# Two expert products of the dense stage done in the middle of the gate build

## The diff under test

The gate build's loop of 15 rounds (the first round is written out ahead of it) is cut in two. Between rounds 7 and 8 of the 16, TensorE waits for the activations and does `up` for chunks 0 and 1. In the first group of the dense stage the two are left out; everything else keeps its order. No other engine's program is changed.

```diff
-                    gates_of(0, True)
-                    with pe.Fori(1, PASS // (4 * GD)) as i:
-                        gates_of(i, False)
-                    end(f"gbuild{l}{b0}")
-
-
                     cbase = ps_ * PK
-                    sbase = sum(split_rows(m) for m in range(l)) * PK
 
                     def up(i, c, sl):
...
+                    gates_of(0, True)
+                    with pe.Fori(1, PASS // (8 * GD)) as i:
+                        gates_of(i, False)
+
+                    pe.wait_ge(s["h_in"], 16 * (ps_ + 1))
+                    up(0, 0, 0)
+                    up(0, 1, 1)
+                    with pe.Fori(PASS // (8 * GD), PASS // (4 * GD)) as i:
+                        gates_of(i, False)
+                    end(f"gbuild{l}{b0}")
+
+
+                    sbase = sum(split_rows(m) for m in range(l)) * PK
+
...
                     def group(i, first, last):
                         for sl in range(SLOTS):
-                            if sl < SLOTS - 1:
+                            if first and sl == 0:
+                                pass
+                            elif sl < SLOTS - 1:
                                 up(i, sl + 1, sl + 1)
                             elif not last:
                                 up(i + 1, 0, 0)
                             down(i, sl, sl, first and sl == 0, last and sl == SLOTS - 1)
 
-                    pe.wait_ge(s["h_in"], 16 * (ps_ + 1))
-                    up(0, 0, 0)
                     group(0, True, False)
```

## The program it belongs to

```python
def peer_ffn(h, wq, subkeys, u_tab, v_tab):
    # per block of 128 tokens: 8 heads, 16 of 16384 experts each
    q = (hb @ wq).reshape(PEER_BLOCK, PEER_HEADS, 2, PEER_DK // 2)
    s = jnp.einsum('thpd,hpnd->thpn', q, subkeys).astype(jnp.float32)
    ...
    g = jax.nn.softmax(best_s, axis=-1)
    a = jax.nn.gelu(jnp.einsum('td,thkd->thk', hb, u_tab[idx]).astype(jnp.float32), approximate=False)
    return jnp.einsum('thk,thkd->td', (g * a).astype(hb.dtype), v_tab[idx])
```

## Baseline

| what | value |
|---|---|
| median of 3 runs | 4898.85 us (4898.61 to 4905.48) |
| the profiled execution | 4899.87 us, span 4898.2 us |
| PE busy | 4547.8 us (93%) |
| DVE, ACT, POOL busy | 64%, 31%, 38% |
| mean granted TensorE clock | 0.975 |
| gate build, layer 0 | L1331 from 1813.3 us; dense stage from 1923.3 us |
| gate build, layer 1 | L1331 until 4075.4 us; dense stage from 4077.3 us |

### Profiler output for the unedited kernel

One profiled execution on the slowest core, in us unless ns is written; L12 is line 12 of the kernel. 1 busy time (PEld: TensorE's weight loads), 2 busy tenths in 40 slices (PEclk: granted clock), 3 DMA queues, 4 the chain that ended last, 5 costly groups with the idle time before them and its releaser, 6 DMA issues.

```text
span 4898.2 us, 75651 instructions
## 1 busy us (share of the span) xinstructions
PE 4547.8 (93%) x25798; PEld 3840.6 (78%) x25798; DVE 3130.4 (64%) x6247; ACT 1531.8 (31%) x2757; POOL 1838.3 (38%) x1918
## 2 busy tenths in 40 slices
PE   8889889999999987999999978899999978999997
PEld 5659778999989975666666665788899977888886
DVE  2673654767558866666666647555675775777777
ACT  2232431544422234000000033333263454232322
POOL 1110220000257767777776301122000045766742
PEclk9999999999999999999999997999999999999999
DMA  4331122656659982999999832212465734999997
GB/s 162 104 121 52 39 70 108 208 190 213 202 201 400 388 310 93 385 391 387 393 403 397 313 117 78 70 62 68 155 211 172 228 119 147 364 358 356 363 356 260
DMA packets 316699, 1103.74 MB, mean 225 GB/s; under 512 B 59392, under 2 KB 108672, under 8 KB 267872
## 3 DMA queue, kind: packets, MB, share of 16 engines
q1 hardware_dynamic: 165024, 648.09, 37.2%
q0 software_dynamic: 151488, 453.35, 24.7%
HBM read 1037.13 MB, written 62.03 MB: 224 GB/s over the span
## 4 chain that ended last, share of the span: by engine, by line
PE 75%; DVE 6%; POOL 6%; issue 6%; ACT 3%; DMA 2%; POOLq 1%; ACTq 0%; DVEq 0%; PEldq 0%; SPq 0%
PE PS L1352 18%; PE PS L1277 16%; PE PS L1361 9%; PE PS L1376 7%; PE PS L1222 6%; POOL arena L671 4%; PE PS L939 3%; PE PS L937 3%; PE PS L1180 3%; PE PS L1259 2%; PE PS L1019 2%; PE PS L998 1%; DMA arena<-in_experts,arena 1%; PE PS L1076 1%; POOL arena L677 1%
## 5 line engine op out<-in xcount | busy, mean ns | idle before, releaser
L671 POOL DMA_INDIRECT arena<-hx,arena x768 | 823.6, 1072 | 603.0 <-POOLq L406 331.2
L1277 PE MATMUL PS<-hS,wS 128*128 128x256 f32 x7680 | 960.4, 286 | 31.8 <-ACT wS L1684 21.0
L1277 PEld LDWEIGHTS PS<-hS,wS 128*128 128x128 f32 x7680 | 940.5, 193 | 42.1 <-issue 18.6
L1352 PE MATMUL PS<-hS,ring 128*128 128x256 f32 x4096 | 927.5, 380 | 10.2 <-POOLq L406 10.2
L1352 PEld LDWEIGHTS PS<-hS,ring 128*128 128x128 f32 x4096 | 778.9, 190 | 173.9 <-issue 60.3
L2485 DVE SCALAR_TENSOR_TENSOR PS<-arena,PS 128x1024 f32<-128x1024 f32 x462 | 593.4, 1284 | 97.8 <-DMA arena<-in_experts,arena 84.9
L677 POOL DMA_INDIRECT arena<-in_experts,arena x465 | 461.4, 992 | 331.3 <-DVE PS L2485 217.1
L2515 DVE TENSOR_TENSOR wS<-ring,wS 128x1024 fp32r<-128x1024 f32 x320 | 391.7, 1224 | 295.7 <-ACT wS L1684 241.0
L1361 PE MATMUL PS<-ring,arena 128*128 128x512 f32 x1024 | 460.3, 592 | 0.4 <-DVE arena L2652 0.4
L1802 ACT ACTIVATE arena<-PS 128x256 f32<-128x256 f32 x256 | 98.2, 384 | 1134.7 <-PE PS L1352 1134.7
L2485 DVE SCALAR_TENSOR_TENSOR PS<-spare,arena,PS 128x1024 f32<-128x1024 f32 x300 | 386.0, 1287 | 103.3 <-DMA spare<-in_experts,arena 87.6
(11 more groups left out here) (331 smaller groups left out, 6422.5 us busy)
## 6 DMA issues: line engine op xcount, KB each, us to landing
ring<-in_experts SPq DMA_DIRECT2D x256, 1024.0 KB
ring<-in_experts SPq DMA_DIRECT2D x384, 512.0 KB
ring<-in_wcat SPq DMA_DIRECT2D x80, 1024.0 KB
hx<-arena SPq DMA_DIRECT2D x384, 128.0 KB
ring<-in_wq SPq DMA_DIRECT2D x40, 1024.0 KB
arena<-in_rpb POOLq DMA_DIRECT2D x96, 128.0 KB, 2.6
arena<-hx,arena POOLq DMA_INDIRECT x768, 6.6
arena<-xs POOLq DMA_DIRECT2D x20, 512.0 KB, 7.9
```

The lines of the kernel that those rows point to most:

```text
L671: pool.indirect_dma_start(out=aX[n][:, k:k + 1], out_offset=None, in_=src, in_offset=bass.IndirectOffsetOnAxis(ap=at[:, k:k + 1], axis=0)) ...
L1277: mm = pe.matmul(bank[6 + c % 2][:, 0:PASS], u[:, k, :], hS[:, h, k, :], start=(part == 0 and k == 0), stop=(part == 2 and k == KD - 1))
L1352: mm = pe.matmul(bank[c % 2][:, 0:PASS], u[:, k, :], hS[:, 0, k, :].bitcast(F32), start=(k == 0), stop=(k == KD - 1))
```

## Timing with the edit

The edit hardly moved the run time (+0.11%).

The changed kernel takes 4903.4 us (median) against 4898.8 us before: a ratio of 1.0011 (95% interval 1.0007 to 1.0016), which is 3.4 to 7.8 us slower. The profiled execution took 4908.3 us, its span is 4906.6 us. It started layer 0's gate build 6.3 us late and the stretch between the layers was 5.6 us short, both in work that the change doesn't touch; so single traces are compared by stretches here, not by spans.

The account below looks back on a forecast made before the run. The prediction took TensorE to bound the kernel nearly everywhere, except in two stretches the change acts on. It summed 4898.9 + 2.4 (layer 1) - 1.4 (layer 0) = 4900 us, range 4893 to 4906 us.

Parts of the forecast that it names:

- The stopped loop: Gate stretch: two expert products of 3.45 us each, less 1.1 us of TensorE idle time, cost 5.8 us.
- The start of layer 1's dense stage: First down product must wait about 3.8 us for value split, gelu, gating and gate split; 3.4 us are given back.
- 2.4 us for layer 1: Layer 1's net loss: gate stretch ends 5.8 us later, dense stage's start gives back 3.4 us.
- GpSimd's late arrival: Layer 0, ahead of the dense stage: TensorE idles 8.56 us waiting for GpSimd's queue, so the 5.8 us are hidden.
- a gathered row: Layer 0's dense stage: VectorE waits 3.91 us for such a row before gating a chunk, so TensorE comes early and waits.
- 1.4 of the 9.20 us: Layer 0's dense stage: 9.20 us of products leave the start, but only 1.4 us are counted as gain.
- The prediction's strongest way to slower: Ring's loads, some 7 us earlier, delay layer 0's rows 4 us; layer 1 recovers nothing: 4910 us; slower chance 0.09.

## Review

### Why the prediction held, and where it missed

The prediction said 4900 us (4893 to 4906), no change that counts. Measured were 4903.4 us against 4898.8, a ratio of 1.0011 (1.0007 to 1.0016): inside the range and within 0.2%, but slower, by an interval that lies wholly above 1, and with a sum whose two layers were both off, in the same direction. The range held because it was wide enough for both.

**The main cause.** The largest part of the loss is layer 1's: the gate build is stopped for 5.7 us, and taking the two products away from the start of the dense stage gives back only 3.4 us, of which slow products behind the new wait take 2.9 us again. From its first gate product to its second down product the kernel before takes 115.4 to 116.0 us in five traces with layer 1 as it was, and 119.9 to 120.3 us in three traces with the change. With the change in layer 1 alone the kernel was 1.0012 (1.0003 to 1.0021) of before. Between the first traces of the kernel before and the changed one the stretch grew by 4.4 us. Layer 0's dense stage added 2.1 us. The 4.4 us are made of (product times by the chain, which counts each from the end of the one ahead):

- +5.7 us: the gate build stops while TensorE does the two products (105.8 us from the first to the last pair of groups, before 100.1).
- -0.8 us: before, the meeting of the engines came 1.0 us after ScalarE's last copy, because GpSimd's queue was last; now it comes 0.2 us after it. The prediction had no such term. In a second trace of the kernel before GpSimd was not late either; there the 0.8 us is missing and the stretch took 115.4 us, so that the loss against it is 4.9 us.
- -3.4 us: the first down product starts 3.7 us after the meeting, no longer 7.2 us.
- +2.9 us: that product takes 5.46 us in place of 2.75, and the next up product 3.71 in place of 3.45.

**The stopped loop, predicted 5.8 us, was right (5.7).** The prediction argued that ScalarE could not work ahead. The trace shows it idle for 6.45 us and VectorE for 5.84 us during the products, and TensorE's own 1.12 us of idle time is back at once. With the two products added in the gate build and also kept at the start, the gate build grew by 5.8 us and the stretch to the second down product by 4.9 us. TensorE's idle time in that loop was a share of a round trip, not free room in which work disappears.

**The start of layer 1's dense stage, predicted 3.8 us to the first down product, was right (3.7).** Its value split, gelu, gating and gate split stood hidden behind the two products before.

**Missed: what TensorE's clock costs after the new wait.** The prediction counted 2.4 us for layer 1, with the first down product at its old duration. TensorE now stands idle 4.54 us before it, and in the 5.4 us after that the granted clock is 0.50, the lower level of 1.2 GHz. This is the term of 2.9 us that was left out. When the idle time was filled with an unused product, with the start of the down product left where it was, that product took 3.0 us at clock 1.00 and the stretch shrank by 2.9 us. The Trainium skill, page "TensorE: Matmul & The Clock Gate", section "HAM oscillation — how this bites in real kernels", describes the same pattern in a kernel that waits for transfers: each stretch of matmuls behind such a wait starts cold. The traces here agree with it at 4.54 us and at 5.1 us of idle time, and before the change too, at 8.56 us: there the two products took 9.04 us in place of 6.9.

**Missed: layer 0 gives back everything, not all but 1.4 us.** The prediction said that GpSimd's late arrival hides the two products in layer 0's gate build, and that a gathered row stops TensorE soon after, so that 1.4 of the 9.20 us are won; it gave no working for the 1.4. The gate build did hide its part: the meeting there comes 110.3 to 113.3 us after GpSimd's first gather in all traces, changed or not, without order. Also right was what would stop TensorE, a gathered row that VectorE must add before it can gate the next chunk. But it stopped one down product earlier than I said: the third one waited 5.15 us and started 22.8 us after the meeting, as before. VectorE's first row moved forward by only 0.9 us, because it waits for gates that GpSimd loads after the meeting, and the row that TensorE waited for was issued 13.0 us after the meeting and took 8.10 us to land. Again a low clock followed the wait, 0.58: the third product took 6.34 us in place of 3.60. The stage became 2.1 us longer with both layers changed and 0.9 us with layer 0 alone, where a gain of 1.4 us had been forecast. With the rows planned from the fifth chunk on the third product didn't wait, and the change then shortened this stage by 7.8 us (880.3 against 888.1 us).

The prediction's strongest way to slower did not come in the traces: ahead of layer 0's dense stage TensorE still stood 4.8 us until the meeting, and layer 1 did recover 3.4 us. Whether the ring's earlier loads delay the rows by less than that was not tested.

**What stays open.** The sum of both layers by the first two traces is 6.5 us, the medians give 4.6 us. Stretches that no change touches wander from trace to trace by up to 10 us, so the whole time can't be closed to a microsecond. The changed kernel with unused products put into TensorE's new idle times had both layers restored in its trace to within 1.5 us of before, yet its time was 1.0010 (1.0001 to 1.0018) of before, so filling the idle times did not make the whole kernel measurably faster. The lower end of that interval is 0.5 us; whether something else rides on it was not settled. The kernel with only its gate loop cut in two and no product moved, 1.0006 (0.9997 to 1.0015), shows no certain cost of another program layout, and does not exclude one of some 2 us. In all seven test kernels the median lies 1.6 to 4.6 us higher above the kernel before than these two stretches account for, even where only the plan of the gathered rows was changed (2.7 us). So it is shown where 4.4 us of layer 1 go, but not that the whole difference of the medians is this.

### What to carry to other kernels

Idle time of an engine is room only if its neighbours can run ahead while it does something else: in a loop where each engine waits for the next one's last step, foreign work costs its full length less one wait. Before work is taken from the start of a stage, list what stood hidden behind it (here 3.7 us of splits and gating in layer 1, gathered rows in layer 0), since that is where the gain stops. And where TensorE is newly left standing (here for 2.75 to 5.85 us), add the slower products behind the wait to the sum.

### What the runs showed of the hardware that was not expected

After 4.54 us without a product TensorE's granted clock was 0.50 for the whole of the next 5.4 us. One unused product of 3.7 us in that gap, ahead of a down product starting at the same place, kept the clock at 1.00. A low clock followed shorter idle times too: in the changed kernel with the rows planned from the fifth chunk on, TensorE stood 2.75 us ahead of layer 0's first down product, which then took 5.37 us in place of 3.60 at a mean clock of 0.68, while 1.63 us ahead of layer 1's dense stage in the kernel before left its two products at 1.00. The whole time of one unchanged program varied from 4887.7 to 4906.8 us on one chip, and a single stretch of it between two traces by 9.7 us, while the 115 us around layer 1's gate build repeated within 0.6 us.
